# Keeping the split x in DRAM for the second projection pass, and reordering GLU rows through DRAM

## The edit

- x is no longer normalised before it is turned. The gains `g_mix` and `g_ple` are loaded as rows, turned once by TensorE and multiplied into the weights as these are split; the rstd is applied to what the products give (the tanh and the GLU value, v; q and k through the eps of their own norm).
- The split high and low parts of each x tile are written to DRAM in the first pass (`keep_parts`) and read back in the second (`load_parts`), which turns and splits nothing.
- x is loaded by plain rows; GLU rows go to DRAM (`glu_out`) and come back by phase (`glu_by_phase`), with channels dealt to groups in a strided order.
- SyncE issues parts and rows of x first, waits for GLU rows a tile later, and issues the small loads (gains of q and k, router weights and biases, sinks) behind the GLU pass.
- The last group of four convolution products comes behind the first tile's q, k and v; some products of q, k, v stand elsewhere among the attention.

```diff
+        XD = nc.dram_tensor("x_parts", (NT, P, 2, D), F32).ap()
+        UD = nc.dram_tensor("glu_rows", (SEQ, C), F32).ap()
...
-            nc.scalar.activation(chunk_view(j, 0), buffer, ACT.Copy).then_inc(s_whi, 1)
+            hi = chunk_view(j, 0)
+            for at, k in gained_parts(j):
+                last = nc.scalar.activation(hi[at], buffer[at], ACT.Copy, scale=1.0 if k is None else gains[:, k:k + 1])
+            last.then_inc(s_whi, 1)
...
+        def gained_lo(out, hi, full, k):
+            return nc.vector.scalar_tensor_tensor(out, full, gains[:, k:k + 1], hi.bitcast(F32), ALU.mult, ALU.subtract)
...
+            def keep_parts(n):
+                sp.wait_ge(s_xl, 2 * n + 2)
+                sp.dma_start(XD[n], x_parts(n)).then_inc(s_xo[n % 2], 16)
+
+            def load_parts(t):
+                if t == 0:
+                    sp.wait_ge(s_z, TS)
+                    sp.wait_ge(s_xo[1], 16 * 4)
+                if t == 1:
+                    sp.wait_ge(s_z, NT)
+                    sp.wait_ge(s_xo[0], 16 * 5)
+                if t >= 2:
+                    sp.wait_ge(s_z, NT + t - 1)
+                sp.dma_start(x_parts(NT + t), XD[t]).then_inc(s_x[(NT + t) % 2], 16)
+
+            def glu_out(t):
+                sp.wait_ge(s_u, t + 1)
+                if t >= 1:
+                    sp.wait_ge(s_uo, 16 * t)
+                sp.dma_start(UD[t * P:(t + 1) * P], u_tile[t % 2]).then_inc(s_uo, 16)
+
+            def glu_by_phase(t):
+                sp.wait_ge(s_uo, 16 * (t + 1))
+                n = P // PH
+                sp.dma_start(u_all[t * n:(t + 1) * n], UD[t * P:(t + 1) * P].rearrange("(p s) c -> p s c", s=PH)).then_inc(s_ui, 16)
...
             load_x(0)
-            sp.dma_start(gmix, a["g_mix"][0].partition_broadcast(P)).then_inc(s_gm, 16)
+            for i, name in enumerate(("g_mix", "g_ple")):
+                sp.dma_start(gain_rows[i * KD:(i + 1) * KD], a[name][0].rearrange("(k p) -> k p", p=P)).then_inc(s_gn, 16)
...
-            for n in range(2, 2 * NT):
-                load_x(n)
-                if 2 <= n < 7:
+            for n in range(2, NT + 3):
+                if n < NT:
+                    load_x(n)
+                if n < 4:
                     load_chunk(n + 2)
...
+                if n - 2 < NT:
+                    keep_parts(n - 2)
+                if 0 <= n - 5 < TS:
+                    glu_by_phase(n - 5)
+                if 0 <= n - 4 < TS:
+                    glu_out(n - 4)
+                if 4 <= n < 7:
+                    load_chunk(n + 2)
...
+            glu_by_phase(TS - 1)
+            load_parts(0)
+            load_parts(1)
...
-                nc.vector.scalar_tensor_tensor(xb[n % 2], xb[n % 2], r, gmix, ALU.mult, ALU.mult).then_inc(s_xn, 1)
...
-                nc.vector.scalar_tensor_tensor(out, gate, 1.0, value, ALU.add, ALU.mult).then_inc(s_u, 1)
+                chain(nc.vector.tensor_scalar(pT[:, 0:C], pT[:, 0:C], 1.0, rsx[:, t:t + 1], ALU.add, ALU.mult))
+                nc.vector.tensor_tensor(out, gate, value, ALU.mult).then_inc(s_u, 1)
...
-                if pair in (0, 2):
-                    pe.wait_ge(s_xl, 2 * n + pair // 2 + 1)
+                if pair == 0:
+                    pe.wait_ge(s_x[n % 2], 16 * (n // 2 + 1))
...
-            for q in range(8):
+            for q in range(7):
                 conv_quad(q)
...
             for pair in range(4):
                 qkv(0, pair)
-            x_turned(0, 1)
+            conv_quad(7)
             qkv(1, 0)
+            qk_turned(0)
             qkv(1, 1)
-            qk_turned(0)
+            score(0, 0)
             qkv(1, 2)
-            score(0, 0)
-            x_turned(0, 0)
             qkv(1, 3)
             prob_transpose(0, 0)
             score(0, 1)
+            qkv(2, 0)
             attend(0, 0)
...
             add_experts(0)
-            x2_norm(0)
+            x2_lo(0)
             add_experts(1)
-            x2_lo(0)
-            x2_norm(1)
             add_experts(2)
...
-                pe.wait_ge(s_3n, t + 1)
+                pe.wait_ge(s_x2, t + 1)
                 for h in range(2):
                     if t >= 1:
                         pe.wait_ge(s_3l, 2 * t + h - 1)
-                    transposes(0, h, xn3[t % 2], h).then_inc(s_3t, 1)
+                    transposes(0, h, R[:, t, :], h).then_inc(s_3t, 1)
```

More of the change, by code:

```diff
@@ L114, in build_step @@
         same = take(CG)
+        gains = take(2 * KD)
+        epsm = take(NT)
         assert top[0] <= CONST, top[0]
@@ L253, in build_step @@
         s_st = sem("conv_state_in")
-        s_gm = sem("mixer_gain_then_pointwise_bias_then_late_gains_in")
-        s_uo = sem("conv_state_out")
+        s_gm = sem("pointwise_bias_then_late_gains_in")
+        s_gn = sem("norm_gains_in")
+        s_gt = sem("norm_gains_turned_then_by_row")
+        s_uo = sem("glu_rows_out")
+        s_ui = sem("glu_rows_by_phase_in")
+        s_xo = [sem("x_parts_out_0"), sem("x_parts_out_1")]
         s_cv = sem("cache_v_in")
@@ L440, in mixer_hi, with gained_parts @@
             region_free(eng, j)
-            nc.scalar.activation(chunk_view(j, 0), buffer, ACT.Copy).then_inc(s_whi, 1)
+            hi = chunk_view(j, 0)
+            for at, k in gained_parts(j):
+                last = nc.scalar.activation(hi[at], buffer[at], ACT.Copy, scale=1.0 if k is None else gains[:, k:k + 1])
+            last.then_inc(s_whi, 1)
         def lo_part(which, out, hi, full):
             return which.tensor_tensor(out, full, hi.bitcast(F32), ALU.subtract)
+        def gained_lo(out, hi, full, k):
+            return nc.vector.scalar_tensor_tensor(out, full, gains[:, k:k + 1], hi.bitcast(F32), ALU.mult, ALU.subtract)
+        def gained_parts(j):
+            whole = slice(None)
+            if j < 4:
+                return [((whole, i), 2 * j + i) for i in range(2)]
+            if j in J_QKV:
+                k, h = 2 * J_QKV.index(j), C // 2
+                return [((whole, 0), k), ((whole, 1, slice(0, h)), k), ((whole, 1, slice(h, C)), k + 1), ((whole, 2), k + 1)]
+            return [((whole,), None)]
         def mixer_lo(eng, which, signal, j):
             eng.wait_ge(s_whi, lo_count(j))
-            lo_part(which, chunk_view(j, 1), chunk_view(j, 0), chunk_buffer(j)[0]).then_inc(signal, 1)
+            hi, lo, full = chunk_view(j, 0), chunk_view(j, 1), chunk_buffer(j)[0]
+            for at, k in gained_parts(j):
+                last = lo_part(which, lo[at], hi[at], full[at]) if k is None else gained_lo(lo[at], hi[at], full[at], k)
+            last.then_inc(signal, 1)
         def weights_ready(eng, j):
@@ L471, in x_source, with x_parts, parts_out, turned @@
             return a["x_prompt"][0, t * P:(t + 1) * P, :] if t < TS else a["x_sample"][0]
[L473 to L477, removed]
+        def x_parts(n):
+            return ahl[:, n % 2, :, :].bitcast(F32)
+        def parts_out(eng, n):
+            eng.wait_ge(s_xo[n % 2], 16 * (n // 2 + 1))
+        def turned(n):
+            return n if n < NT else n - NT
         def project_banks(i):
@@ L535, in load_x @@
                 t = n % NT
[L536 to L541, removed]
+                if 2 <= n < NT:
+                    sp.wait_ge(s_xt, 2 * n - 2)
+                    sp.wait_ge(s_ss, n - 1)
+                elif n in (2 * NT, 2 * NT + 1):
+                    sp.wait_ge(s_xt, 2 * NT)
+                elif n > 2 * NT:
+                    sp.wait_ge(s_x1, n - 19)
+                sp.dma_start(xb[n % 2][0:rows_of(t), :], x_source(t)).then_inc(s_x[n % 2], 16)
+            def keep_parts(n):
[20 more added lines that the diff above has]
+                sp.dma_start(u_all[t * n:(t + 1) * n], UD[t * P:(t + 1) * P].rearrange("(p s) c -> p s c", s=PH)).then_inc(s_ui, 16)
             def load_chunk(j):
@@ L610, in _ @@
                     for i in range(PH):
[L611 to L626, removed]
+                        at = PH - 1 - i
@@ new lines, in _ @@
+                        sp.dma_start(T[at * CG:(at + 1) * CG, :, i + 2:i + 2 + TAPS], TD.rearrange("(c g) j -> c g j", c=CG)).then_inc(s_tapin, 16)
+            glu_by_phase(TS - 1)
+            load_parts(0)
+            load_parts(1)
+            sp.wait_ge(s_u, NT)
+            sp.dma_start(o["new_conv_sample"][0, 0], u2[SAMPLE - HALO:SAMPLE, :]).then_inc(s_uos, 16)
+            sp.dma_start(o["new_conv_prompt"][0, 0], UD[SEQ - HALO:SEQ]).then_inc(s_uos, 16)
+            for h in range(NH):
+                sp.dma_start(gqk[:, h * HD:(h + 1) * HD], a["g_q"][0].partition_broadcast(P)).then_inc(s_ld, 16)
@@ new lines, in _ @@
+            for h in range(NKV):
+                sp.dma_start(gqk[:, QW + h * HD:QW + (h + 1) * HD], a["g_k"][0].partition_broadcast(P)).then_inc(s_ld, 16)
+            sp.dma_start(goa, a["g_oa"][0].partition_broadcast(P)).then_inc(s_ld, 16)
+            for hf in range(2):
+                for j in (0, 2):
+                    h = head_at(hf, j)
```

(103 more changed lines are left out.)

162 lines of the change are left out of this document (48 added, 114 removed).

## The program it belongs to

```python
z = rms_norm(x, g_mix) @ w_in            # 1024 -> q 512 | k 128 | v 128 | a 512 | b 512
q, k = rms_norm(q, g_q), rms_norm(k, g_k)   # per head of 64
u = a * sigmoid(b)                       # GLU
o = band_attention(q, k, v)              # window 128, ALiBi, sinks
c = causal_depthwise(u, w_dw) + b_dw     # width 31
c = silu(layer_norm(c)) @ w_pw + b_pw
x = x + concat(rms_norm(o, g_oa), rms_norm(c, g_oc)) @ w_out
x = x + moe_ffn(rms_norm(x, g_ffn))      # 32 experts, two per token
gate = sigmoid(rms_norm(x, g_ple) @ w_ple_gate)
return x + gate * (p @ w_ple_proj)
# also the last keys, values and GLU rows
```

## Baseline

| what | us |
|---|---|
| median of three runs | 1276.17 (1270.36 to 1278.44) |
| profiled execution, its own time | 1271.74 |
| its span | 1270.0 |
| TensorE busy | 1223.4 (96%) |
| VectorE busy | 958.5 (75%) |
| ScalarE busy | 716.7 (56%) |
| GpSimd busy | 406.9 (32%) |

### Profiler output for the unedited kernel

The page is one execution under the profiler, slowest core; times in us unless marked ns, Lnnn a source line. Parts: engine busy times, 40 slices in busy tenths (PEclk is TensorE's granted clock), DMA queues, the critical chain, the costliest instruction groups (busy, mean ns, idle before and its releaser), DMA issues.

```text
span 1270.0 us, 18373 instructions
## 1 busy us (share of the span) xinstructions
PE 1223.4 (96%) x6397; PEld 1021.7 (80%) x6397; DVE 958.5 (75%) x968; ACT 716.7 (56%) x882; POOL 406.9 (32%) x397
## 2 busy tenths in 40 slices
PE   6999988899999999889999999999999999999998
PEld 5887976778788888478888888888888888877886
DVE  5223866788794225879999999999999999986662
ACT  4213315656672122357778777877777777764221
POOL 1000006675142000034554445443554445530000
PEclk9999999999999999999999999999999999999999
DMA  7831001100244121489999999999999999975521
GB/s 261 170 63 28 14 18 59 34 24 5 79 153 173 67 69 47 149 292 381 375 378 382 381 375 364 377 378 380 385 397 386 406 401 397 397 292 200 166 92 58
DMA packets 79569, 287.45 MB, mean 226 GB/s; under 512 B 32865, under 2 KB 35617, under 8 KB 54175
## 3 DMA queue, kind: packets, MB, share of 16 engines
q1 hardware_dynamic: 69294, 268.93, 57.2%
q0 software_dynamic: 10224, 17.85, 3.7%
HBM read 275.60 MB, written 30.60 MB: 241 GB/s over the span
## 4 chain that ended last, share of the span: by engine, by line
PE 54%; DVE 3%; DMA 1%; issue 1%; ACT 0%; POOLq 0%; POOL 0%; SPq 0%; DVEq 0%; ACTq 0%
PE ps L463 17%; PE ps L465 17%; PE ps L464 17%; PE ps L1932 4%; PE ps L1939 1%; DVE whl L444 1%; DMA mem<-y_rows 0%; DMA mem<-h_rows,mem 0%; DVE mem L1768 0%; DVE mem L1871 0%; DVE mem L1870 0%; DMA y_rows<-mem 0%; PE ps L2294 0%; DVE mem L1760 0%; DVE ahl L444 0%
## 5 line engine op out<-in xcount | busy, mean ns | idle before, releaser
L444 DVE TENSOR_TENSOR whl<-mem,whl 128x2048 fp32r<-128x2048 f32 (+2 forms) x216 | 489.5, 2268 | 36.7 <-ACT whl L1199 25.5
L463 PE MATMUL ps<-whl,ahl 128*128 128x512 f32 x1136 | 449.5, 396 | 4.7 <-DVE ahl L444 2.6
L1199 ACT ACTIVATE whl<-mem 128x2048 fp32r<-128x2048 f32 x202 | 387.3, 1919 | 96.4 <-PE ps L465 96.4
L465 PE MATMUL ps<-whl,ahl 128*128 128x512 f32 x1136 | 437.6, 385 | 0.0
L464 PE MATMUL ps<-whl,ahl 128*128 128x512 f32 x1136 | 436.9, 385 | 0.0
L463 PEld LDWEIGHTS ps<-whl,ahl 128*128 128x128 f32 x1136 | 215.4, 190 | 46.3 <-DVE whl L444 3.9
L465 PEld LDWEIGHTS ps<-whl,ahl 128*128 128x128 f32 x1136 | 214.4, 189 | 43.8
L464 PEld LDWEIGHTS ps<-whl,ahl 128*128 128x128 f32 x1136 | 215.0, 189 | 39.5
L900 POOL DMA_INDIRECT y_rows<-mem x35 | 94.0, 2687 | 293.1 <-DVE mem L1808 292.3
L785 POOL TENSOR_SCALAR mem<-mem 128x1 f32<-128x1 f32 (+2 forms) x68 | 20.4, 301 | 393.3 <-ACT mem L976 362.0
L976 ACT ACTIVATE mem<-mem 128x1024 bf16<-128x1024 f32 (+1 forms) x54 | 49.1, 909 | 161.8 <-DVE mem L1717 97.1
(11 more groups left out here) (231 smaller groups left out, 1325.9 us busy)
## 6 DMA issues: line engine op xcount, KB each, us to landing
mem<-in_w_e_gate SPq DMA_DIRECT2D x66, 1024.0 KB, 8.0
mem<-in_w_e_up SPq DMA_DIRECT2D x66, 1024.0 KB, 7.9
mem<-in_w_e_down SPq DMA_DIRECT2D x66, 1024.0 KB, 8.0
mem<-in_x_prompt SPq DMA_DIRECT2D x24, 512.0 KB, 3.4
mem<-y_rows SPq DMA_DIRECT2D x16, 512.0 KB, 4.8
mem<-in_w_in SPq DMA_DIRECT2D x4, 1024.0 KB, 11.5
mem<-in_w_out SPq DMA_DIRECT2D x4, 1024.0 KB, 6.3
h_rows<-mem SPq DMA_DIRECT2D x8, 512.0 KB, 2.6
```

Source lines behind the costliest of these rows:

```text
L444: return which.tensor_tensor(out, full, hi.bitcast(F32), ALU.subtract)
L463: nc.tensor.matmul(out, act_hi, whl[:, 0, w_at], start=first, stop=False)
L465: return nc.tensor.matmul(out, act_lo, whl[:, 0, w_at], start=False, stop=last)
L1199: nc.scalar.activation(whl[:, 0, slot * CH:(slot + 1) * CH], raw[c], ACT.Copy).then_inc(s_mhi, jobs)
```

## A guess before measuring

TensorE was taken to bound the kernel, busy for 1223 of 1270 us. Terms of 8 + 3 + 2 + 3.5 + 4 = 20.5 us off 1276 gave 1255.5 us, between 1243 and 1270.

## Timing with the edit

Change in run time: -1.4%.

| what | us |
|---|---|
| changed kernel, median of 4 runs | 1258.92 (1256.2 to 1260.25) |
| kernel before, beside it | 1277.31 (1270.36 to 1280.9) |
| ratio, 95% interval | 0.986 (0.9814 to 0.9906) |
| profiled execution: its own time, its span | 1258.54, 1256.8 |

18.4 us less (12.0 to 23.8 by the interval), where 20.5 were forecast. These are lines of the changed kernel's page; TensorE is still busy for 97% of the span, and 8 us of its busy time are gone.

What follows compares the result with a forecast made beforehand.

Steps and rivals of the forecast that it cites:

- the second projection pass: Second pass over x: split parts read back, fewer transposes, waits and chain work; 13 us off.
- transposes: Second projection pass: with the split parts read back, 9 turns of 0.9 us go from TensorE; 8 us.
- waits for low parts: Second projection pass: TensorE's 3.6 us of waits for low parts ahead of transposes go; counted as 3 us.
- a shorter attention chain: Second projection pass: VectorE and ScalarE, with less work, shrink the chain's waits of 5.6 and 4.5 us; 2 us.
- the start: First transpose waits 8.3 us for normalised x; raw x is turned as it lands; 3 to 4 us gained.
- the gate of the layer input: From the sum to the first product: square, rstd, norm and next tile's adds leave the path; 4 us gained.
- The feared slow side: SyncE's in-order waits cost 3 us in each of 9 tiles, convolution writes 7 us more: 1289.7 us; slower by over 1% 0.07.

Runs made afterwards that it cites:

- the repeat: The changed kernel with no edit, timed and profiled again beside the kernel before: 1256.5 us against 1273.25 us, ratio 0.9868.

## Review

### Why the prediction was right in the total, and where some of its terms were not

The prediction took 20.5 us off: 13 from the second projection pass (8 of transposes, 3 of waits for low parts, 2 of a shorter attention chain), 3.5 from the start, 4 from the gate of the layer input. Measured were 18.4 us and, repeated beside the experiments, 16.8 us (1273.25 to 1256.5 us; 13.9 to 19.7 by the interval). The range held and its mechanism, work and waits that leave TensorE's path, did too. That the total came so near is in part luck: the start and the attention chain gave nothing, turns and low parts together gave less than forecast, and gains that no term named made up for some of it.

**The main cause is the shorter path of TensorE through the second pass.** From the first convolution product to the first router product it took 286.1 us before and 273.9 to 275.4 us in four profiles in which this code is the changed one: 10.7 to 12.2 us, for 13 forecast. With x loaded, turned and split a second time, and all else as changed, the kernel was 7.8 us slower and this stretch 7.1 to 8.6 us longer: that half of the gain belongs to the parts kept in DRAM. The remaining 3.6 us or so (286.1 to 282.5 us, single profiles) belong to what that kernel kept: no norms and squares in the second pass, the new order of products, GLU rows through DRAM. Which of them is not shown.

**Transposes and waits for low parts don't add up as two terms.** The forecast took 8 us for nine turns and 3 us for low parts off the path, 11 us in all; put back together they cost 7.8 us. With 64 transposes (eight tiles) put back on TensorE alone, and nothing else, the router's first product came 3.5 us later and the kernel was 3.2 us slower, for 7 us (8 x 0.87) of TensorE's time; 2.4 us of them ran inside a wait for the exponentials, which fell from 5.1 to 2.7 us. With the second split too, TensorE waited 4.3 us more for low parts (0.8 to 5.1) and 2.6 us less for the exponentials (5.1 to 2.5); its idle time in the stretch was 16.9 us, for 16.6 without. So the step "9 x 0.9 = 8 us, and 3 us of waits" was too large by some 3 us, since each fills a wait that another makes.

**The attention chain didn't get shorter by the relief.** The forecast gave 2 us to ScalarE and VectorE having less to do. TensorE waited 4.5 us for the exponentials and 5.6 us for the copied probabilities before, and 4.9 and 5.3 us when the old order of products was put back on the relieved engines: 10.1 and 10.2 us, so this term measured nothing. In the changed kernel the wait for the copied probabilities is gone because products of the next tile were put ahead of the product that waits, and a new one of 3.0 us for the norm of q and k has come. In sum TensorE idled no longer with the old order (16.5 us, for 16.6 in the repeat). That kernel was 3.1 us slower, at a lower granted clock; whether through the order stays open.

**The clock has a part in the 16.8 us.** Over the span TensorE was granted 0.991 to 0.997 in the seven runs of the kernel before beside the repeat, and 0.998 to 0.999 in the repeat's four. A thousandth of 1256 us is 1.3 us of TensorE, so by this estimate a few of the 16.8 us go with the clock. The two profiled executions that were first compared, both at 0.997, are 13.2 us apart (1271.74 and 1258.54 us), with a chance wait of 1.7 us in the second. The forecast had no term for the clock, and whether the change or chance raised it is open.

**The start gave nothing.** The forecast read 8.3 us of TensorE's wait for a normalised x as the path. The first product hung on the first weight chunk: its split began at 9.39 us before and at 9.12 us after, and the first product came 3.1 and 3.2 us later, at 12.45 and 12.34 us. With the chunk issued first, ahead of x, it had landed by 6.05 us, but x and the gains then came later, the first product started at 11.8 us, and the total was no different (ratio to before 0.986, against 0.9868).

**The gate's link was sized right, but part of it was lost on the way to it.** From the second sum to the first product it took 7.9 us before and 4.1 us after, 3.8 us for 4 forecast, and putting the norm back ahead of the turn cost 3.4 us, of which 0.9 us are transposes at a lower clock behind the longer wait. But from the end of the last expert's products to the first product of the gate the time fell only from 20.2 to 18.7 us in both profiles of the changed kernel, 1.5 us. The sums come 2.3 us later behind the experts' products in the repeat (its first sum starts 13.36 us behind them, for 11.05 us before). 0.7 us of this is the last evacuation on VectorE (1.44 us behind the products' end, for 0.71), which stands behind the split of the gate's weights; the rest lies between the scatter of the last rows and their reload. Whether the change or chance made that part slower stays open.

**The feared slow side didn't come.** Neither stores of parts nor GLU rows held TensorE: in the changed kernel's profile it was busy for 108.98 of the 109 us between 13 and 122 us, though the DMA engines' busy share up to 125 us rose from 0.51 to 0.80. The convolution's strided outputs cost VectorE 2.9 us, and TensorE's waits in the convolution rose by 1.5 us (2.0 to 3.5); that the one made the other is not shown.

The parts that were put back one at a time (second turn and split 7.8 us, norm at the gate 3.4 us) make 11.2 of 16.8 us; they needn't add up, since each can hide in the others' waits. The order's 3.1 us are left out, since they go with the clock.

### What to carry to other kernels

Work taken off the busiest engine pays in full only where that engine doesn't wait in the same stage: put the bare work back alone, and see how much of it a neighbouring wait swallows. A long first wait in the list isn't the path of the start; look for what released the first product, and what else lands at the same time. Of a rewrite that also reorders the products, test the order by itself, and add up all of the engine's idle time: a wait that is gone can have moved. Before a difference of 2 or 3 us is laid to an edit, compare the granted clock of the two, and look how far profiles of the same code lie apart.

### What the runs showed of the hardware that was not expected

TensorE's clock. With the norm put back ahead of the turn at the gate, TensorE sat for 3.0 us between its idle products and the transposes. Windows of that kernel (stretch and length in us, then busy time of TensorE's products, weight loads, VectorE, ScalarE and GpSimd, granted clock, DMA share, GB/s) show a granted clock of 0.52 right behind it, the level of 1.2 GHz; eight transposes took 1.94 us there. In the kernel before, behind 0.9 us of idle time, they took 1.06 us, and in the changed kernel without that idle time 1.04 us. This is one profile; that the wait brings the fall is not shown.

```profile
1139.00:1143.00 4.00, 3.44 (x31) 3.24 (x30) 2.45 (x2) 0.57 (x1) 0.00 (x0) 1.00 0.98 382
1143.00:1145.00 2.00, 0.00 (x0) 0.00 (x0) 0.45 (x1) 0.57 (x2) 0.76 (x2) 1.00 1.02 385
1145.00:1148.00 3.00, 2.55 (x12) 2.58 (x13) 2.96 (x4) 1.17 (x3) 0.00 (x0) 0.52 0.70 266
```

The same stretch of work can end at either clock. In the convolution TensorE was idle for 1.8 us ahead of 139 us in the repeat and with the old order, busy for 3.16 of 5 us in both. Behind that the granted clock stayed at 1.00 in the first and fell to 0.67 in the second:

```profile
135.00:140.00 5.00, 3.16 (x28) 3.00 (x28) 4.91 (x8) 3.85 (x8) 0.00 (x0) 1.00 0.06 15
140.00:145.00 5.00, 5.00 (x47) 5.00 (x46) 5.00 (x10) 0.00 (x0) 0.00 (x0) 1.00 0.26 76
```

```profile
135.00:140.00 5.00, 3.16 (x29) 3.00 (x27) 4.91 (x8) 3.35 (x7) 0.00 (x0) 0.99 0.08 20
140.00:145.00 5.00, 5.00 (x33) 5.00 (x32) 4.92 (x10) 0.00 (x0) 0.00 (x0) 0.67 0.24 71
```

With 3.15 or 3.16 us busy there, it fell to 0.66 with the transposes put back and to 0.71 with the first chunk moved, and stayed at 1.00 in the changed kernel and with the norm put back at the gate.

Strided access. The convolution's outputs, written with a step of 32 floats instead of runs of 16, with the bias read in the same step, took 384 ns each on VectorE for 280 before. TensorE's transposes of the GLU, which now read with that step, started every 1.47 us in eights for 1.41 us; each eight took 1.13 to 1.18 us, for 1.07 to 1.12 us. The Trainium skill (SBUF — State Buffer, section "Door 1: The DMA port swizzle") states that an access which crosses to another 16-byte line of SBUF pays a penalty; VectorE's lines agree, while on TensorE hardly any shows.
